# First two projection jobs interleaved by input pair with half weight tiles, input sums later, and another ScalarE order for the queries

### Which function is being tuned?

```python
def rmsnorm(x, g):
    xf = x.astype(jnp.float32)
    y = xf * lax.rsqrt(jnp.mean(xf * xf, axis=-1, keepdims=True) + EPS) * g.astype(jnp.float32)
    return y.astype(x.dtype)
...
    for i in range(DEPTH):
        a = rmsnorm(h, attn_norm_g[i])
        z = a @ w_in[i]
        q, k, v, gb, gc, u = jnp.split(z, SPLITS, axis=-1)
...
        q = apply_axial_rope(rmsnorm(q, q_norm_g[i]), cos, sin)
        k = apply_axial_rope(rmsnorm(k, k_norm_g[i]), cos, sin)
        o_attn = bidir_gqa(q, k, v)
        o_conv = gb * dwconv3(gc * u, mix_conv_w[i])
        mixed = jnp.concatenate([rmsnorm(o_attn, attn_out_g[i]), rmsnorm(o_conv, conv_out_g[i])], axis=-1)
        h = h + mixed @ w_out[i]
        f = dwconv3(rmsnorm(h, ffn_norm_g[i]) @ w_up[i], ffn_conv_w[i])
        g, up = jnp.split(f, 2, axis=-1)
        h = h + (jax.nn.silu(g) * up) @ w_down[i]
        h = h + jax.nn.sigmoid(h @ w_ple_gate[i]) * (p[i] @ w_ple_proj[i])
```

### What does the change do?

The weight tiles of jobs 0 and 1 are loaded, rounded and reduced to low parts in halves of four input tiles. TensorE takes the two jobs by pairs of input tiles: two pieces of job 0, two of job 1, then the next pair. The wait for the constant matrices (`const_in`) moves behind both jobs. The input's sums and their spreading move from pieces 0 and 3 of job 2 to 4 and 6, the sums and spreadings of heads 0 and 1 move within job 3, and ScalarE squares query tile r + 1 ahead of the rounding of tile r - 2.

```diff
--- before.py
+++ after.py
@@ -88,6 +88,7 @@
 PARTS = 3
 JOB_V = (("B", 2), ("B", 0))
 FIRST_JOBS = (("A", 0), ("B", 0))
+FIRST_HALF, SECOND_HALF = slice(0, KT // 2 * P), slice(KT // 2 * P, KT * P)
 KV_JOBS = (("A", 0), ("B", 0))
 RING = (3, 14)
 
@@ -292,6 +293,9 @@
         const_in, gains_set, vec_set, tables_in, eps_set, y_out = (
             ctx.enter_context(nc.semaphore(n)) for n in ("const_in", "gains_set", "vec_set", "tables_in", "eps_set",
                                                          "y_out"))
+        half_in = [ctx.enter_context(nc.semaphore(f"half_in_{s}")) for s in "AB"]
+        half_hi = [ctx.enter_context(nc.semaphore(f"half_hi_{s}")) for s in "AB"]
+        half_lo = [ctx.enter_context(nc.semaphore(f"half_lo_{s}")) for s in "AB"]
         x_in = [ctx.enter_context(nc.semaphore(f"x_in{n}")) for n in range(KT // 2)]
 
         def factor_shape(columns):
@@ -444,13 +448,16 @@
                 if l == 0:
 
                     gains = slice(V_ATTN, V_ATTN + KT)
+                    first_w = [w_in[IN_ORDER[l][g]] for g in range(2)]
                     residual(0)
                     sp.dma_start(vc[:, 0, gains], vec[:, 0, gains]).then_inc(gains_set, 16)
-                    w_in_load(l, 0)
+                    for g in range(2):
+                        sp.dma_start(raw[g][:, FIRST_HALF], first_w[g][:, FIRST_HALF]).then_inc(half_in[g], 16)
                     residual(1)
+                    for g in range(2):
+                        sp.dma_start(raw[g][:, SECOND_HALF], first_w[g][:, SECOND_HALF]).then_inc(raw_in[g], 16)
                     residual(2)
                     residual(3)
-                    w_in_load(l, 1)
                     w_in_load(l, 2)
                     sp.dma_start(mat[:], mats).then_inc(const_in, 16)
                     sp.dma_start(vc[:, 0, KT:N_VEC], vec[:, 0, KT:N_VEC]).then_inc(vec_set, 16)
@@ -674,19 +681,29 @@
 
 
                     between = {
-                        (2, 0): input_sums,
-                        (2, 3): lambda: factor_spread(l, F_IN, "C", T),
-                        (2, 7): lambda: head_sums(l, 0), (3, 0): lambda: head_sums(l, 1),
-                        (3, 2): lambda: head_spread(l, 0), (3, 4): lambda: head_spread(l, 1),
+                        (2, 4): input_sums,
+                        (2, 6): lambda: factor_spread(l, F_IN, "C", T),
+                        (3, 2): lambda: head_sums(l, 0), (3, 3): lambda: head_sums(l, 1),
+                        (3, 5): lambda: head_spread(l, 0), (3, 7): lambda: head_spread(l, 1),
                         (7, 1): first_scores, (7, 3): lambda: turn_v(l)}
                     for r in (2, 3, 4):
                         between |= {(r + 2, 1): lambda r=r: head_sums(l, r), (r + 2, 4): lambda r=r: head_spread(l, r)}
-                    for g in range(N_QKV + FIRST_MIX[l]):
+                    for pair in range(KT // 2):
+                        for g, (s, k) in enumerate(FIRST_JOBS):
+                            if pair == 0:
+                                pe.wait_ge(half_lo[g], 1)
+                            if pair == KT // 4:
+                                pe.wait_ge(lo_made[s].sem, lo_made[s].done(l, k))
+                            for kt in (2 * pair, 2 * pair + 1):
+                                if g == 0:
+                                    pe.wait_ge(in_lo_made.sem, in_lo_made.done(l, kt))
+                                mm = in_piece(s, l, k, kt)
+                            if kt == KT - 1:
+                                mm.then_inc(job_done[s].sem, 1)
+                    pe.wait_ge(const_in, 16)
+                    for g in range(len(FIRST_JOBS), N_QKV + FIRST_MIX[l]):
                         s, k = slot_of(g)
-                        in_job(s, l, k, phase=0 if g == 0 else None,
-                               between={kt: between[g, kt] for kt in range(KT) if (g, kt) in between})
-                        if g == 0:
-                            pe.wait_ge(const_in, 16)
+                        in_job(s, l, k, between={kt: between[g, kt] for kt in range(KT) if (g, kt) in between})
                 else:
                     def keys_sums():
                         pe.wait_ge(z_sq.sem, z_sq.done(l, 0))
@@ -934,16 +951,30 @@
                 if l == 0:
 
                     act.wait_ge(gains_set, 16)
+                    def first_high(g, half):
+
+                        s = "AB"[g]
+                        first = half == FIRST_HALF
+                        act.wait_ge(half_in[g] if first else raw_in[g], 16)
+                        nc.scalar.copy(w_hi[g][:].rearrange("p k n -> p (k n)")[:, half],
+                                       raw[g][:, half]).then_inc(half_hi[g] if first else hi_made[s].sem, 1)
+
                     for t in range(KT):
                         act.wait_ge(x_in[t // 2], 16)
                         nc.scalar.activation(in_hi[:, t, :], h[:, t, :], ACT.Copy,
                                              scale=vc[:, l, V_ATTN + t:V_ATTN + t + 1]).then_inc(in_hi_made.sem, 1)
                         if t == 1:
-                            w_high(l)
-                        if t % 2 and t < 7:
-                            square_in(l, t // 2)
-                    w_high(l)
-                    square_in(l, 3)
+                            for g in range(2):
+                                first_high(g, FIRST_HALF)
+                            square_in(l, 0)
+                        if t == 3:
+                            for g in range(2):
+                                first_high(g, SECOND_HALF)
+                            square_in(l, 1)
+                            square_in(l, 2)
+                        if t == 5:
+                            square_in(l, 3)
+                    ahead[0] += 2
                     w_high(l)
                     for t in range(4, KT):
                         square_in(l, t)
@@ -959,11 +990,18 @@
                     root(0)
                     root(1)
                     w_high(l)
-                    for r in (2, 3, 4):
-                        z_square(l, r)
-                        root(r)
-                        z_high(l, r - 2)
-                        w_high(l)
+                    z_square(l, 2)
+                    root(2)
+                    z_square(l, 3)
+                    z_high(l, 0)
+                    w_high(l)
+                    root(3)
+                    z_square(l, 4)
+                    z_high(l, 1)
+                    w_high(l)
+                    root(4)
+                    z_high(l, 2)
+                    w_high(l)
                     nc.scalar.activation(warm[:], eps[:], ACT.Exp)
                     z_high(l, 3)
                     w_high(l)
@@ -1436,15 +1474,31 @@
 
                 if l == 0:
 
+                    def first_low(g, half):
+
+                        s = "AB"[g]
+                        first = half == FIRST_HALF
+                        if first:
+                            dve.wait_ge(half_hi[g], 1)
+                        else:
+                            dve.wait_ge(hi_made[s].sem, hi_made[s].done(l, 0))
+                        nc.vector.tensor_tensor(w_lo[g][:].rearrange("p k n -> p (k n)")[:, half], raw[g][:, half],
+                                                w_hi[g][:].rearrange("p k n -> p (k n)")[:, half].bitcast(F32),
+                                                ALU.subtract).then_inc(half_lo[g] if first else lo_made[s].sem, 1)
+
                     dve.wait_ge(gains_set, 16)
                     for t in range(KT):
                         low(in_made, (l, t), in_lo[:, t, :], h[:, t, :], in_hi[:, t, :],
                             vc[:, l, V_ATTN + t:V_ATTN + t + 1])
                         if t == 1:
-                            w_low(l, 0)
-                    w_low(l, 1)
-                    add_in(l, 0)
-                    add_in(l, 1)
+                            for g in range(2):
+                                first_low(g, FIRST_HALF)
+                        if t == 3:
+                            for g in range(2):
+                                first_low(g, SECOND_HALF)
+                            add_in(l, 0)
+                        if t == 5:
+                            add_in(l, 1)
                     w_low(l, 2)
                     for k in range(2, len(IN_ADDED[l][0])):
                         add_in(l, k)
```

### What does the profiler show before the change?

One profiled execution on the slowest core, in us unless ns is written; L12 is line 12 of the kernel. 1 busy time (PEld: TensorE's weight loads), 2 busy tenths in 40 slices (PEclk: granted clock), 3 DMA queues, 4 the chain that ended last, 5 costly groups with the idle time before them and its releaser, 6 DMA issues.

```text
span 879.0 us, 12114 instructions; the slowest of 8 cores (874.8 to 879.0 us)
## 1 busy us (share of the span) xinstructions
PE 849.3 (97%) x4676; PEld 722.6 (82%) x4676; DVE 546.3 (62%) x1009; ACT 347.5 (40%) x600; POOL 16.1 (2%) x17
## 2 busy tenths in 40 slices
PE   5999999989999999999999999999999989999998
PEld 3877787768888888888888888887767889999998
DVE  5478878888877777532577776533456855633521
ACT  5337676764444444311344443322223463311210
POOL 0000000000000000000000000000130000000000
PEclk9989999999999999999999999999999988999999
DMA  9422111123223333332223333422049738998961
GB/s 260 123 79 75 56 49 48 48 64 105 96 80 100 98 102 113 115 113 72 72 96 95 97 114 132 138 72 75 22 124 325 218 100 235 285 336 252 313 216 62
DMA packets 31688, 113.75 MB, mean 129 GB/s; under 512 B 5136, under 2 KB 5648, under 8 KB 31376
## 3 DMA queue, kind: packets, MB, share of 16 engines
q1 hardware_dynamic: 31632, 112.98, 41.3%
HBM read 111.22 MB, written 0.44 MB: 127 GB/s over the span
## 4 chain that ended last, share of the span: by engine, by line
PE 82%; DVE 10%; ACT 4%; issue 2%; DMA 1%; SPq 0%; ACTq 0%; DVEq 0%
PE psA L523 10%; PE psB L523 10%; PE psB L513 9%; PE psB L514 9%; PE psB L515 9%; PE psA L513 9%; PE psA L514 9%; PE psA L515 9%; DVE pt_lo L1551 1%; DVE neg_top L1535 1%; ACT w_hi L859 1%; DVE w_lo L1223 1%; ACT probs L1003 1%; PE psD L821 1%; PE psC L821 1%
## 5 line engine op out<-in xcount | busy, mean ns | idle before, releaser
L859 ACT CAST w_hi<-raw 128x1024 fp32r<-128x1024 f32 (+1 forms) x94 | 103.2, 1098 | 116.0 <-PE psA L515 65.9
L1223 DVE TENSOR_TENSOR w_lo<-raw,w_hi 128x1024 fp32r<-128x1024 f32 (+1 forms) x94 | 122.1, 1299 | 13.2 <-ACT w_hi L859 12.9
L513 PE MATMUL psA<-in_hi,w_hi 128*128 128x512 f32 x280 | 113.3, 405 | 10.5 <-DVE w_lo L1223 10.5
L513 PE MATMUL psB<-in_hi,w_hi 128*128 128x512 f32 x280 | 114.3, 408 | 0.4 <-issue 0.4
L515 PE MATMUL psB<-in_hi,w_lo 128*128 128x512 f32 x280 | 110.2, 394 | 0.0
L514 PE MATMUL psB<-in_lo,w_hi 128*128 128x512 f32 x280 | 110.1, 393 | 0.0
L514 PE MATMUL psA<-in_lo,w_hi 128*128 128x512 f32 x280 | 109.8, 392 | 0.0
L515 PE MATMUL psA<-in_hi,w_lo 128*128 128x512 f32 x280 | 109.7, 392 | 0.0
L1113 ACT ACTIVATE mix<-mix,vc 128x512 f32<-128x512 f32 (+1 forms) x88 | 48.8, 555 | 137.5 <-DVE mix L1266 80.6
L513 PEld LDWEIGHTS psA<-in_hi,w_hi 128*128 128x128 f32 x280 | 53.0, 189 | 21.3 <-DVE w_lo L1223 10.5
L513 PEld LDWEIGHTS psB<-in_hi,w_hi 128*128 128x128 f32 x280 | 53.2, 190 | 11.8 <-issue 1.0
(11 more groups left out here) (233 smaller groups left out, 1417.0 us busy)
## 6 DMA issues: line engine op xcount, KB each, us to landing
raw<-in_w_up SPq DMA_DIRECT2D x88, 512.0 KB, 4.1
raw<-in_w_down SPq DMA_DIRECT2D x32, 704.0 KB, 6.3
raw<-in_w_in SPq DMA_DIRECT2D x36, 512.0 KB, 6.7
raw<-in_w_out SPq DMA_DIRECT2D x16, 512.0 KB, 4.4
raw<-in_w_gate SPq DMA_DIRECT2D x16, 512.0 KB, 7.1
h<-in_x SPq DMA_DIRECT2D x4, 512.0 KB, 8.9
mix<-in_w_proj SPq DMA_DIRECT2D x2, 1024.0 KB, 8.1
mix<-mix SPq DMA_DIRECT2D x20, 64.0 KB, 2.0
```

What stands on the lines that cost most here:

```text
L513: nc.tensor.matmul(out, hi_w, hi, start=first, stop=False)
L859: nc.scalar.copy(w_hi[g % PARTS][:].rearrange("p k n -> p (k n)")[:, 0:n], raw[ring_of(l, s, k)][:, 0:n]).then_inc(hi_made[s].sem, 1)
L1223: nc.vector.tensor_tensor(w_lo[i][:].rearrange("p k n -> p (k n)")[:, 0:n], raw[ring_of(l, s, k)][:, 0:n], w_hi[i][:].rearrange("p k n -> ...
```

### What were the times without the change?

| what | value |
|---|---|
| time, median of 3 runs | 880.14 us (879.7 to 880.99) |
| the profiled execution: time | 880.75 us |
| its span, slowest core (7) | 879.0 us |
| spans of all cores | 874.8 to 879.0 us |
| mean granted TensorE clock, all cores | 0.988 (core 7) to 0.996 (core 2) |
| busy in the span of core 7 | TensorE 97%, VectorE 62%, ScalarE 40% |
| chain that ended last | TensorE 82%, VectorE 10%, ScalarE 4% |

### What happened to the run time?

New time over old: 0.9978, so close to no change.

The changed kernel takes 878.6 us at the median, against 880.76 us for the kernel before in the same comparison: ratio 0.9978, 95% interval 0.9968 to 0.9987. Two microseconds are won where 4.0 were forecast.

The account below looks back on a forecast made before the run. The prediction took TensorE to bound the kernel, busy for 97% of the span. Start 2.6, queries 0.4 and clock 1 summed to 4.0 us, so 876.1 us, range 873.0 to 878.9.

Parts of the forecast that it names:

- TensorE's holes and clock: Whole kernel: TensorE is busy 97% of the span, so only time from its holes or clock given back pays.
- The start: Jobs 0 and 1: first product 2.2 us sooner, 0.84 us matrix wait gone, 0.5 us new waiting; net 2.6 us.
- late input pairs: Interleaved start: each input pair feeds twelve products and the last pairs land behind more weights; 0.5 us of new waiting allowed.
- The way that the prediction named for a slower kernel: Start: small interleaved steps leave gaps keeping TensorE at low clock, the moved wait drops it again; 882 us, slower 0.05.
- the wait between the two jobs: Between jobs 0 and 1: TensorE's wait of 0.84 us for the constant matrices goes.
- The queries: Queries' sums: the 1.72 us wait for squares goes, some 1.3 us standing comes at the spreading; about 0.4 us won.
- The clock: After the 1.72 us stand: half speed for some 6 us costs the slowest core about 3 us; 1 us counted.

### Why was the prediction right and wrong?

**The main cause.** The change took 2.2 us off (880.76 to 878.6 us, ratio 0.9978), and ScalarE's new order for the queries made all of it that can be measured. Put alone into the kernel before, the order gave 878.07 us, ratio 0.9974 (0.9964 to 0.9984). It cut TensorE's stop of 1.72 us before the queries' sums to one of 1.35 us at the spreading, took away another of 0.91 us, and the half clock that followed them went too. The interleaved start with half tiles alone gave 0.9991 (0.9980 to 1.0002). On top of the order it added nothing that these intervals, some 0.9 us to either side, can show: the full change, timed twice, gave 0.9978 and 0.9977. The input's and the heads' sums, moved within jobs 2 and 3, were not run alone; from the third job's begin to the scores' first maxima the full change took 45.4 us and the order alone 45.5 us.

**That TensorE's holes and clock are what counts** was right. With the new order and the first product held back by 2.4 us, the scores' first maxima and the mean span of the cores both moved by 1.9 us.

**The start, forecast at 2.6 us, is the step that failed.** The prediction had the first product 2.2 us sooner, and it came 2.0 us sooner (8.5 against 10.5 us). It allowed 0.5 us for late input pairs. That allowance is the term that was mis-sized: interleaving makes both weight tiles land before the third input pair can be used, 2.5 MB instead of the 2.0 MB that job 0 needed before. Until 16 us these loads also ran at a lower rate, 286 GB/s from 12 to 16 us against 324 before. TensorE then stood 0.2 to 2.4 us, 1.0 us on average, and on the slowest core the clock was half behind that stop (0.57 from 18 to 22 us). The way that the prediction named for a slower kernel, gaps at the start that keep the clock low, thus came true on one core of eight here, and on four of eight with the interleaved start alone. The 0.8 us counted for the wait between the two jobs was misread as well: it was idle time of the weight load, while the products behind it stood 0.3 us on average and 0.5 us at most, and on seven of eight cores they began 0.1 us after the next job's low part was done, for which they would have stood anyway. With the new order and that wait moved, the third job began 0.1 us sooner than with the order alone. Another 0.3 us went to more products at the slow pace of the start (0.43 us apart and not 0.23 us), half clock on the slowest core included: they cost 2.1 us on average against 1.8 us before. At the third job 1.1 us was left of the 2.6 us on average (0.9 us in a second profile, 0.1 us with the interleaved start alone), and on the slowest core the third job began at 25.2 us, later than the 24.1 us of the average core before.

The Trainium skill's page "DMA: Bandwidth & Descriptors" puts, under Specifications, the smallest transfer for full rate at 512 B. By that rule rows of 2 KB would cost no rate. The measurement is mixed: with whole tiles the rate from 12 to 16 us was 332 GB/s where alternating halves had 286, but halves of one tile in place had 329.

**What was left of the start was given back in clock.** The full change reached the scores' first maxima 1.0 to 1.2 us before the order alone, and its mean span was 0.3 us shorter in one profile and 0.3 us longer in the other. From the maxima to the end it took 805.4 and 805.9 us, the order alone 804.5 us. In that time its cores had more half clock, 10.7 and 12.4 us against 8.1 us; the 2.6 to 4.3 us more cost half of that, an estimate of 1.3 to 2.1 us, where TensorE bounds. The timed executions say the same: by each core's span and mean clock, about 12 us of half clock in the full change's and about 9 us in the order's. Eleven of 16 cores had half clock between 80 and 96 us, and 4 of 8 with whole-tile loads; with the new order and the old start (three kernels) it was 4 of 24. That the later clock pays the start's gain back is read from profiles and clocks; why an earlier start meets more half clock there stays open. No kernel here set that stretch on or off.

**The queries, forecast at 0.4 us without the clock, were right in mechanism but short of one wait.** The prediction said that the wait for the squares goes, and that TensorE stands some 1.3 us at the spreading instead, since the factors are inverted behind the low keys. The stop there is 1.35 to 1.4 us on every core. On the three cores (2, 4, 6) that had kept the full clock through the old stop, the way from the third job's begin to that spreading fell from about 30.2 us to about 29.7 us: 0.5 us. But these cores also stood 0.91 us for the squares of the next query tile, and that stop, which the prediction did not count, went too. On core 2, which had no half clock there at all, the way from the third job to the scores' first maxima fell from 46.4 us to 45.4 us: 1.0 us.

**The clock, counted at 1 us, was sized about right.** The prediction left open whether a stop of 1.3 us drops the clock as the stop of 1.7 us did. It did not, on any of 48 cores with the new order, while 22 of 24 cores with the old order had half clock between 48 and 72 us, 18 of them right behind the stop of 1.7 us. On the cores that had it at that stop, the same way to the spreading took 31.4 to 32.5 us and now takes 29.7 us: 1.7 to 2.8 us. On four of these five cores only 1.5 us of it is left at the scores' maxima, since, coming later, they had not stood for the next tile's squares; the average of all cores there is 1.5 us too. Another 1.0 us came behind the maxima, where the order's profile has 8.1 us of half clock and the one before 10.7 us. So order and clock, counted at 1.4 us together, brought 2.3 us (0.26% of 880.4 us): about 1.0 us by the waits, and the rest, about 1.3 us, by the clock, an estimate. The start, counted at 2.6 us, brought nothing measurable. The direction was forecast rightly; the sum was too large by 1.8 us, and would have been further off had the queries not brought more than was counted.

The Trainium skill's page "TensorE: Matmul & The Clock Gate" says, under "What's actually happening", that a gate sets the array's clock by how busy the array has been. The trace agrees as far as it goes: the granted clock fell to 0.50, the 1.2 GHz level, right behind a stop of 1.72 us. Beside it, a stop of 1.75 us in the softmax stage was followed by half clock on seven of eight cores in one profile of the full change, and on none of eight when the first product was held back.

### What carries over to other kernels?

When a stop on TensorE is long enough that half clock follows it, shortening it a little may be worth more than the time it holds: here about 1.0 us less standing brought 2.3 us. Shorten it and look at the clock; the same stop does not bring half clock every time. Interleaving two jobs lets the first product start sooner, but it also asks for both jobs' weights before the later inputs; add up the megabytes that must have landed at each product, not only at the first. Test the parts of a change alone: here the smaller part of the forecast made the whole gain, and the larger part gave nothing that could be measured.

### What was not expected of the hardware?

- Time at half clock comes in pieces. In the nine profiles a core's half clock adds up to 0 or to about 3.4, 6.8, 10.2, 13.6, 17, 20.5 or 23.9 us, and the slowest core always has as much as any other or more. Across timed executions the slowest core's mean clock is 0.990 with the full change and 0.989 before, the mean of all cores 0.993 and 0.991.
- The same idle time does not bring the same clock: with one stop of 1.75 us from 80 to 92 us TensorE was busy 10.25 of 12 us in two kernels, at 0.86 in one and at 1.00 in the other.
- The order of loads changed the rate at which they ran: 286 GB/s with alternating halves of two tiles, 332 GB/s with whole tiles, over the same 4 us on eight cores.
- The first products of the kernel run at the pace of half clock: on the slowest core of the kernel with the first product held back they start 0.43 us apart until 19.2 us, later 0.23 us apart, while the profile's clock column reads 1.00 there.
